# Layer norm tail of a hybrid decoder layer: each tile's scaling moved ahead of the next tile's squares

### Which function is being tuned?

```python
out = jnp.einsum('bsd,de->bse', merged, w_o)
y = DN_ALPHA * x + out
mu = jnp.mean(y, axis=-1, keepdims=True)
var = jnp.mean(jnp.square(y - mu), axis=-1, keepdims=True)
return (y - mu) * lax.rsqrt(var + LN_EPS) * ln_g + ln_b      # LN_EPS = 1e-5
```

### Which lines change?

In the loop over tiles 0 to 14, `inverse(t - 1)` and `scale_shift_out(t - 1)` now stand ahead of `project(t)` and `residual(t)` for every tile from 1 on; before, that was so for tile 14 alone, and for tiles 1 to 13 they stood behind `spread(t)` and ahead of `centred_gain(t)`. `centred_gain(14)` moves out of the loop, behind the first half of tile 15's residual. `squares(15, 0, 512, 0)` moves ahead of tile 14's scaling. Tile 14's shift and store are done in two halves of 512 columns.

```diff
@@ def scale_shift_out(t):
-            S.add("pool", lambda e: e.tensor_tensor(out=ob[io][:, :], in0=ob[io][:, :], in1=gb[:, DM:2 * DM], op=ALU.add),
-                  reads=halves("ob", io, 0, DM) + ["gb"], writes=halves("ob", io, 0, DM))
-            store(t, 0, DM)
+            n = 512 if t == last - 1 else DM
+            for c0 in range(0, DM, n):
+                S.add("pool", lambda e, c0=c0: e.tensor_tensor(out=ob[io][:, c0:c0 + n], in0=ob[io][:, c0:c0 + n],
+                                                               in1=gb[:, DM + c0:DM + c0 + n], op=ALU.add),
+                      reads=halves("ob", io, c0, n) + ["gb"], writes=halves("ob", io, c0, n))
+                store(t, c0, n)
@@
         last = TOK // 128 - 1
         for t in range(last):
-            if t == last - 1:
+            if t >= 1:
                 inverse(t - 1)
                 scale_shift_out(t - 1)
             for hf in range(2):
                 project(t, hf)
             residual(t, 0, DM, 0)
@@
             centre(t)
             spread(t)
-            if 1 <= t < last - 1:
-                inverse(t - 1)
-                scale_shift_out(t - 1)
-            centred_gain(t, 0, DM)
+            if t < last - 1:
+                centred_gain(t, 0, DM)
 
         t, i6 = last, last % 6
         d, a = sd[i6], sa[i6]
         project(t, 0)
         project(t, 1)
         residual(t, 0, 512, 0)
+        centred_gain(t - 1, 0, DM)
         inverse(t - 1)
+        squares(t, 0, 512, 0)
         scale_shift_out(t - 1)
-        squares(t, 0, 512, 0)
         residual(t, 512, 512, 1)
         squares(t, 512, 512, 1)
```

### What did one profiled run look like?

One profiled execution on the slowest core, in us unless ns is written; L12 is line 12 of the kernel. 1 busy time (PEld: TensorE's weight loads), 2 busy tenths in 40 slices (PEclk: granted clock), 3 DMA queues, 4 the chain that ended last, 5 costly groups with the idle time before them and its releaser, 6 DMA issues.

```text
span 923.3 us, 15598 instructions; the slowest of 8 cores (922.2 to 923.3 us)
## 1 busy us (share of the span) xinstructions
PE 898.1 (97%) x5904; PEld 508.3 (55%) x5904; DVE 477.0 (52%) x686; ACT 349.4 (38%) x514; POOL 74.3 (8%) x86
## 2 busy tenths in 40 slices
PE   3999999999999999999999999999999999999995
PEld 2786765558585876555545554445444444444442
DVE  4233446745474545845685455554733333333676
ACT  0103348642535235657442222222322222222575
POOL 5000000000000000000000000000000000000266
PEclk9999999999999999999999999999999999999998
DMA  9996112111200212111222212212295122200284
GB/s 127 158 166 99 24 24 35 24 24 24 46 13 1 46 24 35 25 23 26 45 46 46 35 35 46 37 27 41 35 223 138 30 36 37 40 1 1 106 284 181
DMA packets 21673, 55.82 MB, mean 60 GB/s; under 512 B 1760, under 2 KB 9952, under 8 KB 21216
## 3 DMA queue, kind: packets, MB, share of 16 engines
q0 software_dynamic: 16560, 36.97, 25.2%
q1 hardware_dynamic: 4752, 17.33, 5.4%
q10 hardware_dynamic: 288, 0.52, 0.1%
HBM read 83.39 MB, written 8.39 MB: 99 GB/s over the span
## 4 chain that ended last, share of the span: by engine, by line
PE 95%; DMA 2%; DVE 1%; issue 1%; ACT 1%; POOL 0%; DVEq 0%; ACTq 0%; POOLq 0%
PE pp L435 88%; PE pp L684 5%; PE pp L656 3%; DMA wr<-ws 2%; DVE ys L891 0%; ACT PT L662 0%; POOL xC L399 0%; DVE PT L671 0%; DVE ob L929 0%; ACT junk L908 0%; DVE sd L898 0%; DVE ob L949 0%; POOL wr L346 0%; DVEq L104 0%; DVEq L119 0%
## 5 line engine op out<-in xcount | busy, mean ns | idle before, releaser
L435 PE MATMUL pp<-xC,wr 128*128 128x512 bf16 (+2 forms) x2560 | 539.0, 368 | 0.5 <-DMA wr<-ws 0.5
L435 PEld LDWEIGHTS pp<-xC,wr 128*128 128x128 bf16 x2560 | 245.4, 98 | 273.5 <-issue 3.9
L662 ACT ACTIVATE PT<-pp 128x1024 bf16<-128x1024 f32 x96 | 93.0, 1021 | 105.7 <-PE pp L656 91.1
L435 PE MATMUL pp<-wr,xC 128*128 128x256 bf16 x768 | 87.8, 275 | 13.8 <-DMA xC<-xo 13.8
L480 DVE CAST V<-pp 128x512 bf16<-128x512 f32 (+1 forms) x74 | 48.3, 654 | 86.6 <-PE pp L435 86.3
L435 PEld LDWEIGHTS pp<-wr,xC 128*128 128x128 bf16 x768 | 81.2, 119 | 19.5 <-issue 14.1
L346 POOL DMA_DIRECT2D wr<-ws x54 | 29.0, 537 | 746.9 <-PE pp L435 552.1
L864 DVE TENSOR_TENSOR mS<-pp,gcS 128x512 f32<-128x512 f32 x32 | 22.1, 692 | 117.3 <-PE pp L435 117.3
L671 DVE TENSOR_TENSOR PT<-PT,mk_bf 128x1024 bf16<-128x1024 bf16 x96 | 65.4, 690 | 21.7 <-ACT PT L662 19.3
L500 ACT ACTIVATE KT<-pp 128x512 bf16<-128x512 f32 x72 | 41.4, 580 | 79.4 <-PE pp L435 79.4
L857 ACT ACTIVATE gcS<-pp,cst_sb 128x512 f32<-128x512 f32 x32 | 22.0, 687 | 112.3 <-PE pp L435 112.3
(11 more groups left out here) (60 smaller groups left out, 665.5 us busy)
## 6 DMA issues: line engine op xcount, KB each, us to landing
wr<-ws POOLq DMA_DIRECT2D x42, 512.0 KB, 6.2
xt<-xtok SPq DMA_DIRECT2D x16, 512.0 KB, 6.1
out<-ob SPq DMA_DIRECT2D x15, 512.0 KB, 3.2
xH<-xh POOLq DMA_DIRECT2D x4, 1024.0 KB, 56.2
wr<-ws POOLq DMA_DIRECT2D x8, 384.0 KB, 6.1
xC<-xo POOLq DMA_DIRECT2D x4, 512.0 KB, 17.4
xC<-xo POOLq DMA_DIRECT2D x2, 1024.0 KB, 32.4
wo<-wo POOLq DMA_DIRECT2D x2, 1024.0 KB, 20.1
```

The source lines that it names most:

```text
L435: inst = e.matmul(ps[bank][:, c0:c0 + n], lhs[k], rhs[k], start=(k == 0), stop=(k == len(lhs) - 1))
L662: S.add("act", lambda e: e.activation(out=PT[h][:, :], in_=pp[h][:, :], func=AF.Exp), writes=[("PT", h)], banks=[2 * h, 2 * h + 1])
```

### How long did it take before?

| what | value |
|---|---|
| median of 3 runs | 926.95 us (925.59 to 1017.17) |
| the profiled execution's own time | 925.24 us |
| its span on the slowest core | 923.3 us (all cores: 922.2 to 923.3) |
| TensorE matmul busy | 898.1 us, 97% of the span |
| VectorE busy | 477.0 us, 52% |
| ScalarE busy | 349.4 us, 38% |
| GpSimd busy | 74.3 us, 8% |
| granted TensorE clock, core means | 0.996 to 0.997 |

### What was predicted before the run?

The prediction took TensorE to bound the stage before, and VectorE's 3.50 us loop after the change. Delay of +2.9 less 0.1, or +2.2 with the shorter loop, about +2.5 us on 926.3, gave 928.8 us, range 926.6 to 930.2.

### Did it help?

Run time stayed within half a per cent, up by 0.28%.

The changed kernel took 928.42 us against 925.56 us for the kernel before, medians of runs taken beside each other: 2.86 us more. The ratio of their runs, without one run of each kernel (1017.17 and 1035.23 us) that fell into a slower state of the chip, is 1.0028, with a 95% interval of 1.0020 to 1.0036, that is 1.9 to 3.3 us more. The profiled execution's span on the slowest core is 926.5 us (all cores: 925.1 to 926.5), where it was 923.3 us.

A forecast was written before the change was run, and what follows sets the result against it.

The forecast's parts named there:

- TensorE bounds the stage before, one tile in 3.45 us.: Kernel before, up to the last tile: residuals of tiles 12 and 13 start 3.45 us apart, each after waiting 0.44 us for TensorE.
- Tile 0's reciprocal makes tile 1's residual 2.34 us late.: First tiles: tile 1's residual, behind tile 0's reciprocal with a 1.28 us table load in its path, starts at 867.18, not 864.84.
- The loop through ScalarE takes 3.50 us, so a delay is never won back.: Tiles 1 to 14: each residual behind the previous reciprocal makes a 3.50 us loop, 0.05 over TensorE's 3.45; VectorE can't catch up.
- the other two cases: VectorE's loop over thirteen tiles: 3.45 us gives +2.2 us in all; some 0.2 us shorter than TensorE's catches up, giving 925.5 us.
- TensorE loses a few tenths and then runs at VectorE's pace.: Tile 3: the PSUM buffer of tile 1's residual frees at about 868.5, roughly when TensorE wants it, costing a few tenths.
- Tile 14's residual 2.9 us late.: End of the loop: thirteen loops of 3.50 us put tile 14's residual at 912.7 instead of 909.78; 2.3 us late with 3.45.
- The tail gives back 0.1 us.: From tile 14's residual to the final scaling: 6.9 us instead of 7.0, one gain pass swapped with half a residual.
- The sum, +2.5 us: Whole kernel: +2.9 - 0.1, or +2.2 with the shorter loop, about +2.5 us on 926.3 us.

### Why was the prediction right?

The main cause: VectorE works in order, and the change put tile t-1's reciprocal, which waits for ScalarE's squares and root, ahead of tile t's residual, which waits only for TensorE. With the whole change the kernel took 928.42 us, before it 925.6. With ScalarE's order of before put back in tiles 1 to 13, so that of the loop's reordering only VectorE's was left, it took 928.67 us; with both engines' old order put back there, so that only the new tail (the changes to tiles 14 and 15) was left, 925.67.

The stage adds up from three distances between starts on VectorE: from tile 0's residual to tile 1's, from there to tile 14's, and from there to the first final scaling. They are read on core 0 of each profile; the last two columns compare their sum with that of the kernel before (54.99 us) and with the measured difference in time. On the other seven cores the sums differ from these by at most 0.08 us. The measured differences are less sharp: their 95% intervals reach about 0.8 us to either side, 1.1 us in the last row.

| kernel | tile 0's to tile 1's residual | to tile 14's residual | to the first final scaling | sum, against before | measured |
|---|---|---|---|---|---|
| before | 3.04 us | 44.94 us | 7.01 us | | |
| changed | 5.37 | 45.75 | 6.71 | +2.84 us | +2.86 us |
| changed, tile 1 in the old order | 3.04 | 46.22 | 6.70 | +0.97 | +0.96 |
| changed, square root's table loaded early | 3.49 | 45.74 | 6.71 | +0.95 | +0.87 |
| new tail alone, tiles 1 to 13 in the old order | 3.05 | 44.93 | 6.84 | -0.17 | +0.09 (interval -0.7 to +0.9) |
| VectorE's new order and new tail, ScalarE's old order in tiles 1 to 13 | 5.37 | 45.75 | 6.81 | +2.94 | +3.09 |

Point by point:

- "TensorE bounds the stage before, one tile in 3.45 us." Right: VectorE waited for it twelve times in the stage, six of them for 0.44 us.
- "Tile 0's reciprocal makes tile 1's residual 2.34 us late." Right: 5.37 - 3.04 = 2.33 us. The cause, a table load in ScalarE's path, was told too narrowly. With the square root's table loaded by one more instruction ahead of the stage, 1.88 us of it went: 1.28 us for the load, and 0.60 us because ScalarE's first squares then started 0.25 us after the mean instead of 0.86. The other 0.45 us is the loop itself: 3.49 us where tile 1 had come after 3.04. Both the 0.60 us and the short 3.04 us go back mainly to six waits that the program puts ahead of the first squares and ahead of tile 0's residual; the last section shows them.
- "The loop through ScalarE takes 3.50 us, so a delay is never won back." Right: 3.49 us measured, tile after tile, with the order that tile 14 alone had before. It is made of residual 1.24, mean 0.17, squares 1.25 and root 0.30 us; the rest is the reciprocal and the hand-overs between the engines. Neither of the other two cases came: loops of 3.45 us, which would have made it 2.2 us in all, or loops shorter than TensorE's, which would have won the delay back. So the residuals stay late.
- "TensorE loses a few tenths and then runs at VectorE's pace." Right: it stands 0.37 us for tile 1's buffer, and its tiles then start 3.49 us apart. Reckoned from the first residual of the stage, its last matmul ends 1.34 us later than before (914.91 - 0.50 against 913.07), while tile 14's residual is 3.13 us later: with two PSUM buffers TensorE waits only for the residual two tiles back, so VectorE can fall further behind than TensorE.
- "Tile 14's residual 2.9 us late." 3.13 us measured. What was not foreseen is one idle stretch of 0.36 us on VectorE ahead of tile 7's residual; more on it below. The delay adds up from 2.33 us at tile 1, 0.36 us for that stretch and 0.45 us for the thirteen loops (45.75 - 0.36 against 44.94 us).
- "The tail gives back 0.1 us." 0.30 us in the changed kernel (7.01 to 6.71), where TensorE's results lie ready by then. With the new tail alone it is 0.17 us, since the forward half of tile 15's residual then waits 0.19 us for TensorE.
- The sum, +2.5 us, was put between both loop lengths. The mechanism was that of the longer one, whose terms were 2.34 + 0.56 - 0.1 = 2.8 us; the trace has 2.33 + 0.45 + 0.36 - 0.30 = 2.84. That these meet so closely is in part luck: the unforeseen 0.36 us was made up by loops 0.11 us cheaper in all and a tail 0.2 us better than priced. The time, 928.8 us forecast and 928.4 measured, also came close because two misses offset each other: the kernel before was taken at 926.3 us, the average of two runs, 0.7 us above the 925.6 us that it takes, and the sum was 0.4 us too low.

### What carries over to other kernels?

On an in-order engine an instruction that waits for a long path through another engine must not stand ahead of one whose input is ready; a "scale early" reordering can do just that. Add up the loop that the new order closes (here 3.49 us) and compare it with the period of the engine that bounds the stage (3.45 us): if it is longer, even by 1%, every delay at the start, such as a table load or a first instruction, stays until the end. Where a table switch is on such a path, one tiny activation in idle time ahead of the stage takes it off: here 1.97 us for one instruction, of which the load is 1.28 us. Look also at the waits that the program itself puts in a queue: here six that had nothing left to wait for cost 0.33 us on ScalarE and 0.41 us on VectorE at the head of the stage.

### What did the runs show of the hardware that was not expected?

The table load's row says 1.28 us, and taking it off the path gave 1.88 us between the first two residuals. The rest is a late first start: ScalarE began its first squares 0.86 us after the start of the mean that they need, and only 0.25 us after it when a square root of one column had run before. The chain of waits shows why. `ACTq L119` is a wait in ScalarE's queue, the program's `e.wait_ge`. First the changed kernel, then the one with the early load:

```profile
863.82 0.02 ACTq L119
863.84 0.32 issue
864.15 0.02 ACTq L119
...
864.43 0.02 ACTq L119
864.45 0.04 issue
864.49 1.15 ACT junk L908
```

```profile
863.62 0.02 ACTq L119
863.64 0.04 issue
863.68 1.25 ACT junk L909 x2
```

In the changed kernel the wait for the mean (863.82) is followed by six more waits from 864.15 to 864.43, 0.055 us apart: 0.33 us. They are for loads of `x` that were issued in the first 8 us of the execution; the program asks for them because `junk`, which the squares write, lies where `x` was. The added square root writes to that place too, so it takes the six waits over, and they fall into time in which ScalarE is not needed. The remaining 0.28 us is the long first step (0.32 us ahead of 864.15, 0.04 us ahead of the next waits); the early load moves it out of the path as well, to 855.8, again beside the first of the six waits. What it is no run here shows, and taking the six waits off by themselves was not tried. The same six waits stand on VectorE ahead of tile 0's residual, 0.07 us each, 0.41 us in all: that is why tile 1's followed after 3.04 us and not after 3.45.

The Trainium skill, page "ScalarE: Activation LUTs", section "What ACT_TABLE_LOAD costs", gives about 1283 ns for the load, which the trace bears out (1.28 us), and a drain of about 1380 ns beside it, 2.66 us in all. Of such a drain the rows here show nothing: in the changed kernel the sums of the squares are read out until 865.73, the load starts at 865.81, and the root follows at 867.10 as the load ends. By the page's sum the early load alone would have given 2.66 us; the whole run gave 1.88, and the load's part of it is 1.28.

VectorE has an idle stretch of 0.36 us ahead of tile 7's residual, on all eight cores, which the profile of the changed kernel puts down to nothing that it shows ("issue", at 888.98). The kernel before has it too, at the same tile:

```profile
885.91 1.22 DVE L891 SCALAR_TENSOR_TENSOR ys<-xt,pp 128x1024 f32<-128x1024 f32 x1 [0.80 <-PE pp L435]
...
889.02 1.22 DVE L891 SCALAR_TENSOR_TENSOR ys<-xt,pp 128x1024 f32<-128x1024 f32 x1
```

There the wait for TensorE reads 0.80 us instead of 0.44, and the next residual follows after 3.11 us: the slack took it in. In the changed kernel there is no slack, and the 0.36 us is paid in full. In all six traces it stands at the same place in VectorE's order of instructions, ahead of the 1,468th that the trace lists (waits counted), although that is tile 7's residual in one order and a wait ahead of it in the other. So it goes with the place and not with the operation; its cause was not tried and stays open.
